# A gated attention and convolution block with its MLP on eight cores: earlier loads of the second chunk, split hand-overs, shared output banks and a last output group in two parts

**Profiler page.** The page is one execution under the profiler, slowest core; times in us unless marked ns, Lnnn a source line. Parts: engine busy times, 40 slices in busy tenths (PEclk is TensorE's granted clock), DMA queues, the critical chain, the costliest instruction groups (busy, mean ns, idle before and its releaser), DMA issues.

```text
span 2135.9 us, 32364 instructions; the slowest of 8 cores (2121.3 to 2135.9 us)
## 1 busy us (share of the span) xinstructions
PE 2070.7 (97%) x11786; PEld 1054.5 (49%) x11956; DVE 685.7 (32%) x1309; ACT 586.4 (27%) x1122; POOL 134.2 (6%) x255
## 2 busy tenths in 40 slices
PE   5999999999999999999999999999999999999999
PEld 2445555665555544444444444444444444444444
DVE  3453333444434644232323332121112211122111
ACT  3415767865567400111111112100110011001100
POOL 1100000000000000000000000000000000000000
PEclk9999999999999999999999999999999999999999
DMA  8981212211022354434443764444444444444472
GB/s 208 200 186 50 67 37 57 59 59 59 31 45 37 60 89 72 77 71 78 89 82 67 165 143 80 80 79 79 80 81 82 80 80 81 81 79 80 80 150 91
DMA packets 56155, 184.21 MB, mean 86 GB/s; under 512 B 6492, under 2 KB 10716, under 8 KB 55984
## 3 DMA queue, kind: packets, MB, share of 16 engines
q0 software_dynamic: 36112, 130.94, 36.4%
q1 hardware_dynamic: 19872, 51.02, 7.6%
HBM read 304.86 MB, written 8.00 MB: 146 GB/s over the span
## 4 chain that ended last, share of the span: by engine, by line
PE 93%; DVE 2%; issue 2%; DMA 2%; ACT 1%; SPq 0%; DVEq 0%; ACTq 0%
PE pb L606 24%; PE pb L1352 20%; PE pb L1370 20%; PE pb L1275 5%; PE pb L1273 5%; PE pb L1313 4%; PE pb L927 4%; PE pb L905 4%; PE pb L1279 2%; PE pb L1277 2%; DMA res_r<-xs 1%; PE pb L684 1%; DMA head_f<-xs 1%; PE pb L473 1%; ACT PT_r L915 1%
## 5 line engine op out<-in xcount | busy, mean ns | idle before, releaser
L1352 PE MATMUL pb<-xg_r,wring_r 128*128 128x464 bf16 (+1 forms) x2016 | 422.2, 370 | 1.7
L1370 PE MATMUL pb<-mT_r,wring_r 128*128 128x464 bf16 (+1 forms) x2016 | 420.5, 369 | 1.7
L915 ACT ACTIVATE PT_r<-pb,small_f 128x256 bf16<-128x256 f32 (+7 forms) x656 | 348.6, 573 | 143.2 <-PE pb L905 128.5
L1352 PEld LDWEIGHTS pb<-xg_r,wring_r 128*128 128x128 bf16 x2048 | 200.8, 98 | 222.3 <-issue 2.2
L1370 PEld LDWEIGHTS pb<-mT_r,wring_r 128*128 128x128 bf16 x2048 | 200.4, 98 | 221.1
L1360 ACT ACTIVATE mT_r<-tmp_r 128x464 bf16<-128x464 f32 (+1 forms) x128 | 78.0, 609 | 659.7 <-DVE tmp_r L1357 659.7
L154 POOL DMA_DIRECT2D wring_r<-wst x216 | 114.2, 531 | 1585.8 <-PE pb L1352 392.3
L1357 DVE SCALAR_TENSOR_TENSOR tmp_r<-pb,rstd_o_r 128x464 f32<-128x464 f32 (+1 forms) x128 | 85.3, 667 | 340.1 <-PE pb L1352 340.1
L1374 DVE TENSOR_TENSOR h_r<-h_r,pb 128x464 f32<-128x464 f32 (+1 forms) x128 | 84.8, 663 | 336.1 <-PE pb L1370 336.1
L606 PE MATMUL pb<-xg_r,wk_f 128*128 128x512 bf16 (+3 forms) x812 | 189.0, 356 | 0.9
L606 PE MATMUL pb<-wv_f,xg_r 128*128 128x512 bf16 x667 | 175.7, 382 | 2.3 <-issue 0.4
(11 more groups left out here) (147 smaller groups left out, 1397.1 us busy)
## 6 DMA issues: line engine op xcount, KB each, us to landing
wring_r<-wst POOLq DMA_DIRECT2D x216, 512.0 KB, 5.7
stage_r<-xs SPq DMA_DIRECT2D x30, 512.0 KB, 4.3
wk_f<-wqk POOLq DMA_DIRECT2D x12, 512.0 KB, 24.9
xst_r<-xs SPq DMA_DIRECT2D x10, 512.0 KB, 11.4
tok_r<-xr POOLq DMA_DIRECT2D x9, 512.0 KB, 5.1
wv_f<-wv POOLq DMA_DIRECT2D x8, 512.0 KB, 22.6
res_r<-xs SPq DMA_DIRECT2D x16, 256.0 KB, 6.1
yT<-h_r SPq DMA_DIRECT2D x16, 256.0 KB, 4.2
```

The lines of the kernel that those rows point to most:

```text
L915: act(lambda e: e.activation(out=PT[:bt, pi, 0:Wq], in_=sb[:bt, 0:Wq], func=AF.Exp, bias=bias, scale=rnk2[par][:bt, j * 8 + h:j * 8 + h + ...
L1352: ins = e.matmul(pb[bank][:, :Wt], lhsT=wu[:, kc, :], rhs=xg[t][:, kc, hl:hl + Wt], start=(kc == 0), stop=(kc == KC - 1))
L1370: ins = e.matmul(pb[bank][:, :Wt], lhsT=wd[:, kc, :], rhs=uT[:, kc, TSL[t]], start=(kc == 0), stop=(kc == KC - 1))
```

**Timings so far.**

| what | value |
|---|---|
| profiled execution, its own time | 2139.47 us |
| its span, slowest core (a core with 464 + 512 own tokens) | 2135.9 us |
| spans of the eight cores | 2127.1, 2122.5, 2135.5, 2121.3, 2129.2, 2123.8, 2135.9, 2126.6 us |
| busy: TensorE, its weight loads, VectorE, ScalarE | 97%, 49%, 32%, 27% |
| chain that ended last: TensorE, VectorE, issue, DMA | 93%, 2%, 2%, 2% |
| last stage, mean of one matmul, weight load, VectorE add (L1370, L1374) | 369 ns, 98 ns, 663 ns |
| stores of the output after 2100 us, median to landing | 2.0 us |
| granted TensorE clock, mean of each core | 0.990 to 0.997 |

**Task.**

```python
xn = rms_norm(h, norm_mix)                       # h: 16 meta tokens + 4096 tokens, 2 batches, D = 2048
q, k, v, fg, cb, cc, cx, gl = split(xn @ w_in)
q, k = rms_norm(q), rms_norm(k)                  # per head, 8 heads of 128
log_f = log_sigmoid(fg + b_fgate)                # a decay of its own for each token and head
a = (softmax(q k^T / sqrt(128) + F[t] - F[s], causal) v) @ w_attn_out      # F = cumsum(log_f)
c = (cb * causal_conv3(cc * cx)) @ w_conv_out
g = sigmoid(gl + b_gate)
h = h + (g[0] * a + g[1] * c) @ w_o
h = h + square(relu(rms_norm(h, norm_mlp) @ w_up)) @ w_down                # inner width 8192
return h[:, 16:]
```

**Change tried.** Five things are changed. The loads of the second own chunk wait for the second head's query weight instead of the third's. The diagonal blocks of a head share an output bank by two (by all of them where their number is odd) and are evicted together. The group of gate and mixer matmuls is split into two with waits of their own. W_o begins with two column blocks of the first chunk, and the end of its norm is issued behind the first up projection. The last output group is cut in two along the tokens.

```diff
-        def unit(h, b0, k, j, nj, diag, ust):
+        def unit(h, b0, k, j, nj, diag, ust, pos=0, many=1):
...
-                    if j == 0:
+                    if j == 0 and pos == 0:
                         oi, _ = o_r.next()
                         ust["o"] = (pb[6 + oi], pk[6 + oi])
...
+                            y = x + pos
+                            ins = e.matmul(ob[:, y * 129:(y + 1) * 129], lhsT=PT[:bt, pi, o2:o2 + 128], rhs=Vg[:bt, vi, j, h % 4, :],
+                                           start=(j == 0 and y == 0), stop=(j == nj - 1 and y == k + many - 2))
...
-                    if j == nj - 1:
-                        evict(ob, okey)
+                    if j == nj - 1 and pos == many - 1:
+                        for y in range(many):
+                            evict(ob, okey, b0 - pos + y, y)
...
+                    many = 2 if nb % 2 == 0 else nb
+                    mine.append((qfirst[c] + r, 1, r + 1, True, r % many, many))
...
-    sl1 = issue(xoff[1], W[1], [front.wqk[QA - 2]])
+    sl1 = issue(xoff[1], W[1], [front.wqk[QA - 3]])
...
-            pe(mm4, [kac, kg0, kg1, ("cT", t)] + aTk + xk(t), [pk[b0 + i] for i in range(4)])
+            pe(gates, [kg0, kg1] + xk(t), [pk[b0 + 2], pk[b0 + 3]])
+            pe(mixed, [kac, ("cT", t)] + aTk, [pk[b0], pk[b0 + 1]])
...
-    for cb in range(16):
-        wo, ko = wtile()
+    for cb, t in [(cb, t) for t in range(nown) for cb in range(2)] + [(cb, t) for cb in range(2, 16) for t in range(nown)]:
+        if t == 0:
+            wos[cb] = wtile()
+        wo, ko = wos[cb]
...
+    def mlp_norm():
+        while pend:
+            pend.pop(0)()
         for t in range(nown):
...
                 pe(mm, [ku] + xk(t), [pk[bank]])
+                if fq == fb == t == 0:
+                    mlp_norm()
...
+                last = fq == NQ - 1 and cb == KC - 1 and t == nown - 1
+                cuts = [0, W[t] - 128, W[t]] if last else [0, W[t]]
+                for x, y in zip(cuts, cuts[1:]):
```

More of the change, by code:

```diff
@@ L926, in mm @@
                             o2 = qoff[b0 + x] - q0
-                            ins = e.matmul(ob[:, x * 129:(x + 1) * 129], lhsT=PT[:bt, pi, o2:o2 + 128], rhs=Vg[:bt, vi, j, h % 4, :],
-                                           start=(j == 0 and x == 0), stop=(j == nj - 1 and x == k - 1))
+                            y = x + pos
+                            ins = e.matmul(ob[:, y * 129:(y + 1) * 129], lhsT=PT[:bt, pi, o2:o2 + 128], rhs=Vg[:bt, vi, j, h % 4, :],
+                                           start=(j == 0 and y == 0), stop=(j == nj - 1 and y == k + many - 2))
                         return ins
@@ L932, in pv, with evict @@
                     users[vkey] -= 1
-                    if j == nj - 1:
-                        evict(ob, okey)
-                def evict(ob, okey):
+                    if j == nj - 1 and pos == many - 1:
+                        for y in range(many):
+                            evict(ob, okey, b0 - pos + y, y)
+                        if ust.get("last") and on_head is not None:
+                            clk.at(0.5, lambda: on_head(h))
+                def evict(ob, okey, b0, y):
+                    r = b0 - qfirst[c] if diag else None
                     dec, dk = (decd2[par][:, r * 8 + h:r * 8 + h + 1], ("decd", par)) if diag else (dec2[par][:, h:h + 1], ("dec", par))
                     akeys = [("acc", h, b) for b in range(b0, b0 + k)]
-                    ov = ob[:, 0:k * 129].rearrange("p (k c) -> p k c", k=k)
+                    ov = ob[:, y * 129:(y + k) * 129].rearrange("p (k c) -> p k c", k=k)
                     av = acc[:, h, b0:b0 + k, :]
@@ L945, in evict @@
                             [okey, dk] + akeys, akeys)
-                    if ust.get("last") and on_head is not None:
-                        clk.at(0.5, lambda: on_head(h))
                 pvq.append(pv)
@@ L956, in attn_stream @@
                 for r in range(nb):
-                    mine.append((qfirst[c] + r, 1, r + 1, True))
+                    many = 2 if nb % 2 == 0 else nb
+                    mine.append((qfirst[c] + r, 1, r + 1, True, r % many, many))
             for b0, k in trips:
-                mine.append((b0, k, nb, False))
-            for i, (b0, k, nj, diag) in enumerate(mine):
-                ust = {"last": i == len(mine) - 1}
+                mine.append((b0, k, nb, False, 0, 1))
+            for i, (b0, k, nj, diag, pos, many) in enumerate(mine):
+                if pos == 0:
+                    ust = {"last": i + many == len(mine)}
                 for j in range(nj):
-                    out.append((h, unit(h, b0, k, j, nj, diag, ust)))
+                    out.append((h, unit(h, b0, k, j, nj, diag, ust, pos, many)))
         return out
@@ L1269, in emit_rank, with gates @@
             Wt, hl = W[t], halo[t]
-            def mm4(e, t=t, b0=b0, wac=wac, wg0=wg0, wg1=wg1, Wt=Wt, hl=hl):
+            def gates(e, t=t, b0=b0, wg0=wg0, wg1=wg1, Wt=Wt, hl=hl):
                 for kc in range(KC):
@@ L1275, in mm4, with mixed @@
                     ins = e.matmul(pb[b0 + 3][:, :Wt], lhsT=wg1[:, kc, :], rhs=xg[t][:, kc, hl:hl + Wt], start=(kc == 0), stop=(kc == KC - 1))
+                return ins
+            def mixed(e, t=t, b0=b0, wac=wac, Wt=Wt):
                 for hh in range(8):
@@ L1303, in emit_rank @@
     NBK = 8 - nown
-    for cb in range(16):
-        wo, ko = wtile()
-        for t in range(nown):
[L1307 to L1337, removed]
+    wos = {}
+    for cb, t in [(cb, t) for t in range(nown) for cb in range(2)] + [(cb, t) for cb in range(2, 16) for t in range(nown)]:
+        if t == 0:
+            wos[cb] = wtile()
+        wo, ko = wos[cb]
+        bank = unit % NBK
+        unit += 1
+        Wt, hl = W[t], halo[t]
+        def mm(e, wo=wo, bank=bank, t=t, Wt=Wt):
+            for kc in range(KC):
+                ins = e.matmul(pb[bank][:, :Wt], lhsT=wo[:, kc, :], rhs=mT[:, kc, TSL[t]], start=(kc == 0), stop=(kc == KC - 1))
+            return ins
+        pe(mm, [ko, ("mT", t)], [pk[bank]])
+        si, sk = res_r.next()
+        x0 = (cb // 2 * 2 * HEAD + cb % 2 * (Wt + hl) if t == 0 else xoff[t] + cb * Wt) + hl
+        S.dma("sp", res[si][:, :Wt], xs[:, x0:x0 + Wt], writes=[sk])
+        hk = ("h1", cb, t)
+        dve(lambda e, si=si, cb=cb, bank=bank, t=t, Wt=Wt: e.tensor_tensor(out=h1[:, cb, TSL[t]], in0=pb[bank][:, :Wt], in1=res[si][:, :Wt], op=ALU.add),
+            [pk[bank], sk], [hk])
+        qi, qk = sq_r.next()
+        act(lambda e, qi=qi, cb=cb, t=t, Wt=Wt: e.activation(out=sqs[qi][:, :Wt], in_=h1[:, cb, TSL[t]], func=AF.Square), [hk], [qk])
+        pend.append(lambda qi=qi, qk=qk, cb=cb, t=t, Wt=Wt: pe(
+            lambda e: e.matmul(pb[NBK + t][:, :Wt], lhsT=ones_bf[:], rhs=sqs[qi][:, :Wt], start=(cb == 0), stop=(cb == KC - 1)),
+            [qk, "ones_bf"], [pk[NBK + t]]))
+        if len(pend) > 2:
+            pend.pop(0)()
+        dve(lambda e, cb=cb, t=t, Wt=Wt, hl=hl: e.tensor_scalar(out=xg[t][:, cb, hl:hl + Wt], in0=h1[:, cb, TSL[t]], scalar1=cc(C_GMLP + cb),
+                                                              scalar2=None, op0=ALU.mult), [hk, "cst"], [("xg", t, cb)])
@@ L1340, in emit_rank @@
+    def mlp_norm():
+        while pend:
+            pend.pop(0)()
+        for t in range(nown):
+            a = rstd_o[:, RSL[t]]
+            act(lambda e, a=a, t=t: e.activation(out=a, in_=pb[NBK + t][:, :W[t]], func=AF.Ln, scale=1.0 / D, bias=cc(C_EPS)),
+                [pk[NBK + t], "cst"], [rk_o(t)])
+            act(lambda e, a=a: e.activation(out=a, in_=a, func=AF.Exp, scale=-0.5), [rk_o(t)], [rk_o(t)])
     uT = mT
@@ L1363, in emit_rank, with mm @@
             for t in range(nown):
[L1364 to L1377, removed]
+                last = fq == NQ - 1 and cb == KC - 1 and t == nown - 1
+                cuts = [0, W[t] - 128, W[t]] if last else [0, W[t]]
+                for x, y in zip(cuts, cuts[1:]):
+                    bank = 4 + unit % 4
+                    unit += 1
+                    def mm(e, wd=wd, bank=bank, c0=C0[t] + x, w=y - x):
+                        for kc in range(KC):
+                            ins = e.matmul(pb[bank][:, :w], lhsT=wd[:, kc, :], rhs=uT[:, kc, c0:c0 + w], start=(kc == 0), stop=(kc == KC - 1))
+                        return ins
+                    pe(mm, [kd, ("mT", t)], [pk[bank]])
+                    hk = ("h1", cb, t)
+                    if x:
+                        S.inherit([("h1", cb, t, x)], part)
+                        hk = ("h1", cb, t, x)
+                    elif last:
+                        part = [("h1b",)]
+                        S.inherit(part, [hk])
+                    sl = slice(C0[t] + x, C0[t] + y)
+                    dve(lambda e, cb=cb, bank=bank, sl=sl, w=y - x: e.tensor_tensor(out=h1[:, cb, sl], in0=h1[:, cb, sl], in1=pb[bank][:, :w], op=ALU.add),
+                        [pk[bank], hk], [hk])
+                    if fq == NQ - 1:
```

(1 more changed line is left out.)

**Outcome.** Change in run time: -0.41%.

The changed kernel takes 2131.05 us against 2139.92 us: the ratio is 0.9959, 95% interval 0.9944 to 0.9973, so about 8.9 us faster (5.8 to 12.0). The profiled execution took 2131.05 us.

A forecast was written before the change was run, and what follows sets the result against it. TensorE, busy 97% of the span, was taken to bound the kernel, so only single waits of the slowest core could be won: -4.6 - 1.2 - 0.2 + 1.0 = -5.0 us, giving 2135.2 us, range 2131.5 to 2138.5.

The forecast's parts named there:

- The attention term: Attention's diagonal blocks: shared output banks halve the evictions a next bank waits for; of 2.4 us, 1.2 us won.
- All three waits: Before cT 1.6 us, before mT 1.0, before the last squares 2.0: covered by independent matmuls, 4.6 us won.
- a fall of the clock: Third and fourth heads: late weights stop TensorE 3 us each, clock falls, about 2142 us; slower by over 0.2%: 0.05.
- The cost of the earlier loads: Third head's weight, sharing DMA engines with the second chunk's loads, may come late: 1 us lost, between 0 and 3.
- The other half of that step: Second chunk's 4.1 us wait is reached through the fourth head's query norm, not a transfer; earlier loads win nothing.
- A gain of 0.2 us: Kernel's end: last add saves 0.45 us, store perhaps 0.5, 16 further matmuls cost about 0.75; net 0.2 us won.

**Why the prediction was wrong: the banks and the clock.**

**The main cause of the outcome.** About 8.9 us were won, where 5.0 were forecast; the slowest core's profile shows 8.7 of them. The larger part is the split hand-overs: the gates no longer wait for the convolution (1.7 us), and from the first W_o matmul to the first down projection 3.7 + 1.3 = 5.0 us went, together 6.7 us. The second is the shared output banks, 4.1 us in the attention's diagonals. Against them stood 2.1 us in the early stages: -6.7 - 4.1 + 2.1 = -8.7. With the hand-overs alone the cores that came last were 6.1 us shorter than before on average; with the whole change but no shared banks the kernel took 0.9964 of the time before (0.9951 to 0.9977), with all of it 0.9957.

**The attention term was mis-sized.** The prediction took the 2.4 us of waits for an output bank that the table of waits names, and half of that, 1.2 us. With the banks shared the stretch from the last chunk sums to the last transpose took 130.9 us instead of 135.0: 4.1 us. The error has two parts. The table undercounts: it has only the idle time behind the end that the profile gives to the matmul before, and leaves the shortest out. Two places of one head that lost 0.31 and 0.64 us were shown as 0.41 us together; in the whole stretch 1.8 us were named, while the named matmuls started 2.6 us later and others of the same kind lost 1.3 us more. Missing records are not the cause, as a core with a record of every matmul has the same 2.4 us in its table. And there was no reason to halve: where two diagonal blocks share a bank, no bank wait is left in the table. At some of these places the adds that free a bank stood in VectorE's queue behind a key tile's cast and squares, at others VectorE had been idle (2.59 us before one of them) and TensorE waited for the add itself. The Trainium skill, "Perfetto Trace Analysis", section "Optimizing Tensor Performance", says that independent matmul groups should rotate through different PSUM banks, so that one is emptied while the next is filled. The trace agrees with the reason and qualifies the rule: with two banks and groups of one to four short matmuls, two groups to a bank did better than one on cores 2 and 6, which have four blocks to a chunk. On cores 0 and 4, with three blocks to a bank in one chunk and two in the next, the same stretch took 126.2 to 126.3 us in five traces with the banks shared and 124.6 in a sixth, and 125.6 to 125.8 in ten without. The waits for a bank were gone there too. But in those five the granted clock was 0.83 from 263 to 273 us, in the sixth and in the ten others 1.00: about 1 us was won, and by that share 1.7 us lost to the clock. Whether sharing the banks brings this fall on stays open.

**The hand-overs were right as waits and short by the clock.** All three waits, 4.6 us by the table, went as forecast, each covered by over 3 us of independent matmuls. What was left out is that the 2.0 us wait before the up projections was followed by a granted clock of 0.90 and 0.93 in two stretches of 10 us, 1.7 us more. The prediction named a fall of the clock only as a risk of the change, not as a cost already paid before it. It is a matter of chance: without the hand-overs it was there in three of six traces of the slowest cores, with them in none of eight, nor in two with the norm moved alone; moving the norm alone won 2.1 us on these cores, so that experiment does not show it as a steady saving. The Trainium skill, "TensorE: Matmul & The Clock Gate", section "What's actually happening", says: "the default state is throttled, and activity releases the throttle", and that the number of slow matmuls at a kernel's start differs between runs of one kernel. The trace agrees with the first, as the clock fell behind the wait of 2.0 us and was back at 1.00 granted from 1300 us on, while TensorE was busy; the six traces, three with the fall and three without, show such a difference in the middle of a kernel.

**The cost of the earlier loads did not come.** The prediction charged 1 us, as the third head's weight had landed only 0.6 us before a row of 16 matmuls at 33.11 us. With the loads alone let go 3.8 us earlier the kernel took 0.9997 of the time before (0.9987 to 1.0008), and on the slowest cores no query weight was waited for. The other half of that step was right: the wait at the second chunk's first matmul stayed at 3.7 us, since it is ended by the fourth head's query norm and not by a transfer. The row was misread: counting 16 matmuls to a head, its first eight are the second head's, and the third head's begin at 34.67 us, 2.3 us after the weight landed. The weight that the loads delayed was the fourth head's: on cores 2 and 6 it landed 3.8 to 5.3 us behind the third's in the eight traces with earlier loads, 2.1 to 3.1 us in the eight without, and still 0.4 to 3.4 us ahead of its first matmul. On other cores that margin was not enough: of 32 traces of single cores with the earlier loads nine have a wait for a query weight, of up to 1.8 us, of 32 without them two, of 0.2 and 0.3 us; none is on cores 2 and 6. In the changed kernel it is core 3's, which ends early:

```profile
PE pb L606 <- DMA wk_f<-wqk: 1.3, 1, 1.3
```

The Trainium skill, "DMA: Bandwidth & Descriptors", section "Issuing engines are not separate DMA queues", says that transfers issued by different engines run on the same 16 DMA engines and interleave. The waits of up to 1.8 us agree.

**The end came out level.** A gain of 0.2 us was forecast for the cut last group. From the first down projection to the end of the span both kernels took 741.2 us. The last add was 0.4 us shorter, but it started 0.2 us later with the 16 further matmuls, and the end came 0.3 us later behind it, where the forecast had the last store half a microsecond shorter. It was not run by itself.

**What stays open.** The 2.1 us in the early stages of the profiled execution come from falls of the clock at other places (0.83 and 0.72 granted over 10 and 12 us where the kernel before had 1.00). The time of the last chunk sums on cores 2 and 6 was between 588.3 and 593.4 us over all traces here, in programs that differ there by little but the loads and a few diagonal blocks; with the norm moved alone, which changes nothing up to there, it was 593.1 us on one core and 590.4 on the other, as against 590.1 and 590.4 before. What sets off these falls is not shown. This scatter is why the banks' 4.1 us appeared as 5.4 and 2.3 us in two comparisons of mean spans. How the 8.9 us divide in the time of the slowest core is therefore known to a few microseconds, while the stretches are known to tenths.

**What to carry to other kernels.**

Price a wait by the distance between two instructions that both kernels have, or by TensorE's starts in the timeline, and take the table of waits as a lower bound: it counts idle time alone and leaves short waits out. A row of merged matmuls can span two weights, so count them before reading off when a weight is first used. When a hand-over between stages stalls TensorE, put a group of independent matmuls in front of what waits, and look at the granted clock behind the stall before pricing it. With few PSUM banks, two short groups to a bank make fewer changes of bank for VectorE to serve in time; check it for each shape of core, since the core that comes last changes.

**What the runs showed that was not expected.**

- The clock can fall without a long wait in front of it: at 111.81 us, after the same instructions at the same times, with no named wait over 1.02 us in the 20 us before, the same eight matmuls took 1.89 us in one execution and 2.97 in the other.
- The cores with three chunks (0 and 4) can come last as well: 2127.1 and 2129.2 us in the kernel before's profile, 2134.1 us on average on a second chip. Part of it is W_o, whose stretch to the first up projection took 139.7 to 143.7 us there without the hand-overs, with up to 4.6 us of waits of the norm's sums.
